# A decoder layer's FFN input: split of g times x1 instead of the normalised x1, with the norm's factor applied to the up result

## The chip, the cores and the metric

The kernel runs on one core of one Trainium2 chip. The metric is the device time of one execution in microseconds (us). TensorE does matrix products, VectorE and ScalarE elementwise work, GpSimd elementwise work too, and SyncE issues most of the transfers between DRAM and the on-chip memory SBUF. Products are accumulated in PSUM, which VectorE and ScalarE read.

## The reference, cut to what matters

One layer of a decoder trunk for 1024 prompt positions and 8 sample positions, model width 1024, in float32. After a mixing part with three branches come the output projection, two norms and a gated FFN with a causal convolution over three positions:

```
x = x + rms_norm(mixed, g_mix_post)              # mixed = sum of gated branches @ w_out
h = rms_norm(x, g_ffn_pre)                       # x here is called x1 below
up = h @ w_up                                    # width 2 * 2816
c = conv_b + sum(up[t - 2 + j] * conv_w[j] for j in 0..2)
gate, val = split(c)
f = (gelu(gate) * val) @ w_down
x = x + rms_norm(f, g_ffn_post)
# rms_norm(x, g) = x * rsqrt(mean(x * x) + 1e-6) * g
# outputs beside x: among others the last rows of up (the new convolution state)
```

## The kernel before

All 1032 positions (1024 + 8) are worked on together, with the model width on the 128 partitions: `trunk[128, 8, 1032]` holds the residual stream as KT = 8 tiles of 128 rows. The positions are cut into NCH = 3 column thirds of CH = 344. A product of full accuracy is made of three products of rounded halves: weights are split into `w_hi` (GpSimd, line 561) and `w_lo` (VectorE, `split_lo`, line 1074), and the inputs into `h_hi` and `h_lo`, and TensorE adds w_lo h_hi, w_hi h_lo and w_hi h_hi. Weight tiles come through two buffers `stage[0]`, `stage[1]` (SyncE, `fetch`, line 389); even tiles use buffer 0 and PSUM `ps[0]`, odd ones buffer 1 and `ps[1]`.

Each engine has its own queue, whose order is written out by hand; engines wait for each other on counting semaphores. The place that the change touches is the join between the output projection and the FFN:

* TensorE computes the last two tiles of the output projection by thirds (`M_PARTS`, from line 1771). ScalarE takes each part out (`m_part_out`), with its square; VectorE adds the squares up (`add_part_squares`), and TensorE sums them over the partitions with a product by ones (`mean_squares`). ScalarE makes the factor from that, Ln and then Exp (`rstd_m`, lines 897 and 899).
* VectorE applies the factor (`residual(c)`, line 1315) and adds x: odd tiles itself (line 1321), even ones are added by GpSimd (line 664). That is x1. ScalarE squares each tile of x1 (`x1_squares`, line 919) into six buffers, TensorE sums the squares (`x1_square_sums`, line 1767), and ScalarE makes the second norm's factor (`rstd_x`).
* VectorE multiplies x1 by g and that factor into `hn` (`ffn_h`, line 1334), ScalarE rounds it into `h_hi` (`h_out`, line 924), and VectorE subtracts for `h_lo` (line 1338).
* VectorE's order is: residual of third 0, split of the first up tile, `ffn_h(0)` with the split of the second up tile inside, residual of thirds 1 and 2, `ffn_h(1)`, `ffn_h(2)`.
* TensorE computes the first pair of up tiles by thirds (line 1812), with the sums of x1's squares of thirds 1 and 2 behind third 0, and then all other tiles with `unit` (line 1484), tile after tile.

When x1 of all thirds is complete, SyncE copies `trunk` to DRAM (`x1_dram`, line 513), since `trunk` is used for the FFN's result; the weight tiles of the second up pair (the loop in lines 514 and 515) are issued on the same queue behind that copy.

In the FFN loops (groups of 8, 7 and 7 pairs of up tiles, each followed by 8 down tiles), ScalarE takes an up tile out of PSUM twice, once as `up` (line 967) and once scaled by the middle convolution weight as `conv` (line 969), and its last ten columns as `tails` (line 968). VectorE adds the two other convolution terms (lines 1364 to 1372). Then follow gelu on ScalarE, the product with the other half (line 1376) and the split into `g_hi` (line 974) and `g_lo` (line 1378).

Of the kernel before, what the change touches and what calls it, by code (L numbers as in the profile page):

```python
# [20 lines left out]
F32 = mybir.dt.float32  # L21
# [3 lines left out]
ALU = mybir.AluOpType  # L25
# [6 lines left out]
def build(nc, x_prompt, x_sample, state_pool, cache_k, cache_v, page_table, state_conv,  # L32
# [99 lines left out]
    with ctx:  # L132

        def sb(name, shape, dt=F32, scope=ctx):
            return scope.enter_context(nc.sbuf_tensor(name, shape, dt))
# [113 lines left out]
        hn = [sb(f"hn{i}", [P, CH], F32, s_res) for i in range(3)]  # L249
        x_sq = [sb(f"x_sq{i}", [P, CH], F32, s_res)[:, :] for i in range(3)]  # L250
# [49 lines left out]
        late = slice(Y_WHOLE * P, T)  # L300
        x1_dram = nc.dram_tensor("x1_scratch", [P, KT, T], F32, kind="Internal").ap()
# [9 lines left out]
        def sem(name):  # L311
# [24 lines left out]
            sq_made, ss_added, xr_in, mr_made, hn_made, hn_hi, h2_made, x1_out, conv_step,  # L336
# [17 lines left out]
            "hn_made", "hn_hi", "h2_made", "x1_out", "conv_step", "gelu_made", "gv_made",  # L354
# [327 lines left out]
        def _(act):  # L682
# [218 lines left out]
            LN_ORDER = [("m", 0), ("x1", 0), ("m", 1), ("m", 2), ("x1", 1), ("x1", 2)]  # L901
# [5 lines left out]
            def rstd_x(c):  # L907
                act.wait_ge(sx_used, (c + 1) * KT)
                rstd_of(c, rx_made, LN_ORDER.index(("x1", c)) + 1, ps[1][:, c, :])

            def x1_squares(c, first, end):
                for k in range(first, end):
                    j = c * KT + k
                    act.wait_ge(x1_odd if k % 2 else x1_even, c * (KT // 2) + k // 2 + 1)
                    if j >= len(x_sq):
                        act.wait_ge(sx_used, j + 1 - len(x_sq))
                    else:
                        act.wait_ge(ss_added, SUMS0)
                    A(x_sq[j % len(x_sq)], trunk[:, k, cols[c]], ACT.Square).then_inc(xsq_made, 1)

            def h_out(c):
                for k in range(KT):
                    act.wait_ge(hn_made, c * KT + k + 1)
                    A(h_hi[:, k, cols[c]], hn[(c * KT + k) % 3][:, :], ACT.Copy).then_inc(hn_hi, 1)
# [16 lines left out]
            x1_squares(0, 0, KT // 2)  # L941
            m_part_out(3)
            x1_squares(0, KT // 2, KT)
            rstd_x(0)
            rstd_m(1)
            m_part_out(4)
            h_out(0)
            m_part_out(5)
            x1_squares(1, 0, len(x_sq))
            rstd_m(2)  # L950
            x1_squares(1, len(x_sq), KT)
            x1_squares(2, 0, len(x_sq) - 1)
            rstd_x(1)
            x1_squares(2, len(x_sq) - 1, KT)
            h_out(1)
            rstd_x(2)
            h_out(2)
# [110 lines left out]
        def _(dve):  # L1068
# [242 lines left out]
            def residual(c):  # L1311

                dve.wait_ge(rm_made, c + 1)
                for k in range(KT):
                    V.tensor_tensor(trunk[:, k, cols[c]], trunk[:, k, cols[c]], rstd[:, cols[c]], ALU.mult
                                    ).then_inc(mr_made, 1)
                    if c == 0 and k == 1:
                        dve.wait_ge(xg_sb, len(XT_GROUPS))
                    if k % 2:
                        dve.wait_ge(mr_made, c * KT + k + 1)  # L1320
                        V.tensor_tensor(trunk[:, k, cols[c]], trunk[:, k, cols[c]], x_t[:, k, cols[c]], ALU.add
                                        ).then_inc(x1_odd, 1)

            def ffn_h(c):

                dve.wait_ge(rx_made, c + 1)
                for k in range(KT + 1):
                    j = c * KT + k
                    if c == 0 and k == KT // 2:
                        split_lo(1, U_UP[0] + 1)  # L1330
                    if k < KT:
                        if j >= 3:
                            dve.wait_ge(h2_made, j - 2)
                        V.scalar_tensor_tensor(hn[j % 3][:, :], trunk[:, k, cols[c]], g_ffn[:, k:k + 1],  # L1334
                                               rstd[:, cols[c]], ALU.mult, ALU.mult).then_inc(hn_made, 1)
                    if k > 0:
                        dve.wait_ge(hn_hi, j)
                        V.tensor_tensor(h_lo[:, k - 1, cols[c]], hn[(j - 1) % 3][:, :],
                                        h_hi[:, k - 1, cols[c]].bitcast(F32), ALU.subtract).then_inc(h2_made, 1)

            add_part_squares(0)
            residual(0)
            add_part_squares(1)
            split_lo(0, U_UP[0])
            ffn_h(0)
            add_part_squares(2)
            residual(1)
            residual(2)
            ffn_h(1)
            ffn_h(2)  # L1350
# [114 lines left out]
        def _(pe):  # L1465
# [298 lines left out]
            def x1_square_sums(c):  # L1764
                for k in range(KT):
                    pe.wait_ge(xsq_made, c * KT + k + 1)
                    M(ps[1][:, c, :], ones[:, :], x_sq[(c * KT + k) % len(x_sq)], start=(k == 0), stop=(k == KT - 1),
                      skip_group_check=True).then_inc(sx_used, 1)

            pe.wait_ge(xr_in, 32)  # L1770
            for n, (u, c) in enumerate(M_PARTS):
# [31 lines left out]
            pe.wait_ge(w_lo_made, U_UP[0] + 4)  # L1803
            for c in range(NCH):
                order = [(k, par) for k in range(KT) for par in range(2)]
                if c == NCH - 1:
                    order = [(k, par) for par in range(2) for k in range(KT)]
                for k, par in order:
                    pe.wait_ge(h2_made, c * KT + k + 1)
                    x_hi, x_lo = hs[k]  # L1810
                    for n, (w, x) in enumerate(((w_lo, x_hi), (w_hi, x_lo), (w_hi, x_hi))):
                        t = M(ps[par][:, c, :], w[par][:, k, :], x[:, cols[c]], start=(k == 0 and n == 0),
                              stop=(k == KT - 1 and n == 2), skip_group_check=True)
                    if c == NCH - 1 and k == KT - 1:
                        t.then_inc(unit_done, 1)
                if c == 0:
                    mean_squares(2)
                    x1_square_sums(1)
                    x1_square_sums(2)
# [134 lines left out]
```

## Time and profile before

| what | us |
|---|---|
| median of 3 runs (lowest, highest) | 1868.93 (1868.17, 1869.82) |
| the profiled execution | 1867.63 |
| its span, first to last instruction | 1865.9 |
| TensorE busy in the span | 1817.3 |
| VectorE busy | 826.0 |
| ScalarE busy | 559.3 |
| GpSimd busy | 276.7 |

Times on a timeline are counted from the span's start. PE is a product on TensorE, PEld its weight load, DVE VectorE, ACT ScalarE, POOL GpSimd and SP SyncE. A product's duration overlaps the next one's, so the step from start to start is what counts for TensorE. An instruction of VectorE or ScalarE that follows another one starts a little before that one's end. The join described above lies between 1040 and 1110 us.

### The profile page before, as it was taken

The page shows a single profiled execution, that of the slowest core. Times are in us where ns is not written, and L with a number is a line of the kernel's source. Part 1 is how long each engine was busy: PE and PEld are TensorE (multiplying, and loading weights), DVE is VectorE, ACT ScalarE, POOL GpSimd, SP SyncE. Part 2 cuts the span into 40 slices and gives each one's busy share as a digit, 9 for nine tenths or more (in the row PEclk, how much of TensorE's full clock was granted, in tenths as well). Part 3 has the DMA queues.
Part 4 walks back from the last instruction along what each step waited for, and adds up shares of the span by engine and source line. Part 5 has one row for each costly group of instructions (what it writes and reads, how often), then busy time and mean ns, then how long its engine had stood idle before and what let it go on. Part 6 is the DMA issues. An engine that isn't in the chain of part 4 may idle for free.

```text
span 1865.9 us, 28821 instructions
## 1 busy us (share of the span) xinstructions
PE 1817.3 (97%) x11113; PEld 1722.3 (92%) x11113; DVE 826.0 (44%) x1079; ACT 559.3 (30%) x882; POOL 276.7 (15%) x321
## 2 busy tenths in 40 slices
PE   6999999999999999999999999999999999999998
PEld 6878787879699899999999879999999999999997
DVE  5565657575334423232242584442134442344436
ACT  5565757471100100000032452221022220122224
POOL 1121212120133211111110220000000010100002
PEclk9999999999999999999999999999999999999999
DMA  5202020205411111111131031111111111111312
GB/s 166 69 24 68 23 68 23 68 23 175 119 44 47 34 51 51 57 34 41 49 137 57 12 137 45 46 54 47 45 45 45 44 40 52 45 45 51 134 31 97
DMA packets 162283, 113.74 MB, mean 61 GB/s; under 512 B 5389, under 2 KB 152213, under 8 KB 161947
## 3 DMA queue, kind: packets, MB, share of 16 engines
q1 hardware_dynamic: 161035, 108.34, 19.5%
q10 hardware_dynamic: 1200, 4.75, 0.7%
q8 instruction: 31, 0.51, 0.1%
q14 instruction: 17, 0.14, 0.0%
HBM read 95.86 MB, written 13.40 MB: 59 GB/s over the span
## 4 chain that ended last, share of the span: by engine, by line
PE 87%; ACT 5%; DVE 4%; issue 2%; DMA 1%; SPq 0%; ACTq 0%; POOL 0%; DVEq 0%; POOLq 0%
PE ps L1484 67%; PE ps L1494 10%; PE misc L1576 3%; PE misc L1470 1%; ACT zl L736 1%; ACT zl L741 1%; PE ps L1750 1%; PE ps L1560 1%; ACT att L753 1%; PE ps L1561 1%; PE ps L1564 1%; PE ps L1566 1%; DVE hn L1334 1%; PE ps L1470 0%; DMA kv_pg<-in_cache_v 0%
## 5 line engine op out<-in xcount | busy, mean ns | idle before, releaser
L1074 DVE TENSOR_TENSOR w_lo<-stage,w_hi 128x1024 fp32r<-128x1024 f32 x148 | 198.4, 1341 | 579.6 <-POOL w_hi L561 579.2
L1484 PE MATMUL ps<-h_hi,w_lo 128*128 128x344 f32 x1896 | 404.2, 322 | 0.8 <-DVE y_lo L1272 0.8
L1484 PE MATMUL ps<-h_lo,w_hi 128*128 128x344 f32 x1896 | 402.8, 321 | 0.0
L1484 PE MATMUL ps<-h_hi,w_hi 128*128 128x344 f32 x1896 | 400.7, 320 | 0.0
L561 POOL TENSOR_SCALAR w_hi<-stage 128x1024 fp32r<-128x1024 f32 x148 | 158.4, 1070 | 1263.1 <-PE ps L1484 1059.6
L1484 PEld LDWEIGHTS ps<-h_hi,w_lo 128*128 128x128 f32 x1896 | 319.5, 188 | 2.9 <-issue 1.4
L1484 PEld LDWEIGHTS ps<-h_lo,w_hi 128*128 128x128 f32 x1896 | 321.2, 189 | 0.0
L1484 PEld LDWEIGHTS ps<-h_hi,w_hi 128*128 128x128 f32 x1896 | 316.3, 188 | 0.0
L967 ACT ACTIVATE up<-ps 128x1032 f32<-128x1032 f32 x44 | 45.5, 1034 | 354.6 <-PE ps L1484 352.9
L1494 PE MATMUL ps<-h_hi,w_lo 128*128 128x344 f32 x408 | 136.7, 335 | 0.0
L1494 PE MATMUL ps<-h_lo,w_hi 128*128 128x344 f32 x408 | 131.0, 321 | 0.0
L1494 PE MATMUL ps<-h_hi,w_hi 128*128 128x344 f32 x408 | 130.7, 320 | 0.0
L838 ACT ACTIVATE gate<-ps 128x1032 f32<-128x1032 f32 x24 | 24.8, 1033 | 352.9 <-PE ps L1484 352.9
L1484 PE MATMUL ps<-g_hi,w_lo 128*128 128x344 f32 x486 | 103.6, 321 | 1.3 <-DVE g_lo L1378 1.3
L1484 PE MATMUL ps<-g_lo,w_hi 128*128 128x344 f32 x486 | 103.2, 320 | 0.0
L1484 PE MATMUL ps<-g_hi,w_hi 128*128 128x344 f32 x486 | 102.6, 319 | 0.0
L1576 PE MATMUL misc<-att,v_tok 128*128 128x128 f32 (+2 forms) x192 | 80.8, 503 | 5.0 <-ACT att L753 4.9
L604 POOL TENSOR_SCALAR s_hi<-sums 128x128 fp32r<-128x128 f32 (+2 forms) x96 | 52.5, 546 | 222.7 <-DVE sums L1161 125.7
L1484 PEld LDWEIGHTS ps<-g_hi,w_lo 128*128 128x128 f32 x486 | 81.4, 188 | 1.9 <-DVE g_lo L1378 1.9
L1484 PEld LDWEIGHTS ps<-g_lo,w_hi 128*128 128x128 f32 x486 | 82.2, 189 | 0.0
L1484 PEld LDWEIGHTS ps<-g_hi,w_hi 128*128 128x128 f32 x486 | 81.0, 188 | 0.0
L1494 PEld LDWEIGHTS ps<-h_hi,w_lo 128*128 128x128 f32 x408 | 76.9, 188 | 2.5 <-issue 0.2
(269 smaller groups left out, 2521.1 us busy)
## 6 DMA issues: line engine op xcount, KB each, us to landing
stage<-in_w_in SPq DMA_DIRECT2D x48, 512.0 KB, 3.8
stage<-in_w_up SPq DMA_DIRECT2D x44, 512.0 KB, 3.8
stage<-in_w_down SPq DMA_DIRECT2D x16, 448.0 KB, 3.4
stage<-in_w_branch SPq DMA_DIRECT2D x24, 256.0 KB, 2.7
x_scratch<-trunk SPq DMA_DIRECT2D x1, 4128.0 KB, 12.6
x_back<-x_scratch SPq DMA_DIRECT2D x1, 4128.0 KB, 13.0
x_tok<-in_x_prompt SPq DMA_DIRECT2D x8, 512.0 KB, 8.3
kv_pg<-in_cache_k SPq DMA_DIRECT2D x16, 256.0 KB, 3.6
```

What stands on the lines that cost most here:

```text
L561: nc.gpsimd.tensor_scalar(w_hi[par][:, :, :], stage[par][:, :, :], 1.0, 0.0, ALU.mult, ALU.add).then_inc(w_hi_made, 1)
L604: nc.gpsimd.tensor_scalar(s_hi[c % 4][:, 0:W], sums[c % 2][:, 0:W], 1.0, 0.0, ALU.mult, ALU.add).then_inc(hi_ready, 1)
L736: A(zl[c % 4][:, 0:W], z_bank[c][:, 0:W], ACT.Abs, bias=bias_p[:, hh:hh + 1]).then_inc(abs_made, 1)
L741: A(t, t, ACT.Exp, scale=-1.0).then_inc(e_made, 1)
L753: A(att[c % 2][:, 0:W], z_bank[c][:, 0:W], ACT.Exp, bias=bias_p[:, hh:hh + 1]).then_inc(att_ready, 1)
L838: A(chunks(gate[k][:, :]), ps[0], ACT.Sigmoid).then_inc(ps_free[0], 1)
L967: A(chunks(up[k][:, :]), ps[k], ACT.Copy)
L1074: V.tensor_tensor(w_lo[par][:, :, :], stage[par][:, :, :], w_hi[par][:, :, :].bitcast(F32), ALU.subtract).then_inc(w_lo_made, 1)
L1334: V.scalar_tensor_tensor(hn[j % 3][:, :], trunk[:, k, cols[c]], g_ffn[:, k:k + 1], rstd[:, cols[c]], ALU.mult, ALU.mult).then_inc(hn_made, 1)
L1484: last = M(ps[par][:, c, :], w[par][:, k, :], x[:, c * CH:(c + 1) * CH], start=(k == 0 and s == 0), stop=(k == n - 1 and s == 2))
L1494: t = M(out, w[par][:, i // 3, :], x[:, c * CH:(c + 1) * CH], start=(i == 0), stop=(i == n - 1), skip_group_check=True)
L1576: M(misc[:, q0:q0 + W], v_tok[:, kb, :], att[c % 2][:, 0:W], start=top, stop=last, skip_group_check=True).then_inc(pv_done, 1)
```

## The change

* VectorE's `ffn_input(c)` takes the place of `residual(c)` and `ffn_h(c)`: behind each multiplication and addition of a tile of x1 it makes `h_lo` of the tile two places back, as g times x1 minus `h_hi`. The squares of the second part are added inside third 0, behind tile 5. The split of the first up tile comes behind all of third 0, that of the second one behind the addition of the last parts' squares.
* ScalarE's `x1_use` makes `h_hi` as the rounded g times x1 (no factor), and then the square, tile by tile; there are eight buffers of squares instead of six, and no `hn`.
* TensorE sums the squares into `misc` instead of `ps[1]`; the sums of third 0 leave the last part of the output projection, and the sums of third c come behind the first up pair's products of third c (those of third 2 between the end of the even and of the odd tile). In third 0 all products of the even tile come first, then a mean square, then those of the odd tile.
* In the FFN loops VectorE takes the up tile out of PSUM, multiplied by the second norm's factor; ScalarE makes `tails` and the scaled `conv` from `up` in SBUF instead of PSUM.

```diff
+            def x1_use(c, first, end):
                 for k in range(first, end):
                     j = c * KT + k
                     act.wait_ge(x1_odd if k % 2 else x1_even, c * (KT // 2) + k // 2 + 1)
+                    A(h_hi[:, k, cols[c]], trunk[:, k, cols[c]], ACT.Copy, scale=g_ffn[:, k:k + 1]).then_inc(hn_hi, 1)
                     if j >= len(x_sq):
-                        act.wait_ge(sx_used, j + 1 - len(x_sq))
+                        act.wait_ge(sx_used, j - len(x_sq) + 1)
                     else:
                         act.wait_ge(ss_added, SUMS0)
                     A(x_sq[j % len(x_sq)], trunk[:, k, cols[c]], ACT.Square).then_inc(xsq_made, 1)
...
             rstd_m(0)
+            x1_use(0, 0, 2)
             m_part_out(3)
+            x1_use(0, 2, 5)
+            m_part_out(4)
+            x1_use(0, 5, 7)
+            rstd_m(1)
+            x1_use(0, 7, KT)
+            m_part_out(5)
+            rstd_m(2)
+            x1_use(1, 0, 5)
             rstd_x(0)
+            x1_use(1, 5, KT)
+            x1_use(2, 0, 5)
             rstd_x(1)
+            x1_use(2, 5, KT)
             rstd_x(2)
...
-                        act.wait_ge(unit_done, j * 2 + (U_UP[g] + k + 1))
-                        A(chunks(up[k][:, :]), ps[k], ACT.Copy)
-                        A(tails[:, f, :].rearrange("p o t -> p (o t)"), last_cols(k, TAIL), ACT.Copy)
-                        A(chunks(conv[k][:, :]), ps[k], ACT.Identity, bias=conv_par[:, 3, f],
-                          scale=conv_par[:, 2, f]).then_inc(ps_free[k], 1)
+                        act.wait_ge(ps_free[k], j + freed(f"up{g}", k, 1))
+                        A(tails[:, f, :].rearrange("p o t -> p (o t)"), up[k][:, T - TAIL:T], ACT.Copy)
+                        A(conv[k][:, :], up[k][:, :], ACT.Identity, bias=conv_par[:, 3, f],
+                          scale=conv_par[:, 2, f]).then_inc(up_scaled, 1)
...
+            def ffn_input(c):
                 dve.wait_ge(rm_made, c + 1)
+                for k in range(KT + 2):
                     if k < KT:
+                        V.tensor_tensor(trunk[:, k, cols[c]], trunk[:, k, cols[c]], rstd[:, cols[c]], ALU.mult
+                                        ).then_inc(mr_made, 1)
+                        if c == 0 and k == 1:
+                            dve.wait_ge(xg_sb, len(XT_GROUPS))
+                        if k % 2:
+                            dve.wait_ge(mr_made, c * KT + k + 1)
+                            V.tensor_tensor(trunk[:, k, cols[c]], trunk[:, k, cols[c]], x_t[:, k, cols[c]], ALU.add
+                                            ).then_inc(x1_odd, 1)
+                    if k > 1:
+                        dve.wait_ge(hn_hi, c * KT + k - 1)
+                        V.scalar_tensor_tensor(h_lo[:, k - 2, cols[c]], trunk[:, k - 2, cols[c]], g_ffn[:, k - 2:k - 1],
+                                               h_hi[:, k - 2, cols[c]].bitcast(F32), ALU.mult, ALU.subtract
+                                               ).then_inc(h2_made, 1)
+                    if c == 0 and k == 5:
+                        add_part_squares(1)
             add_part_squares(0)
+            ffn_input(0)
             split_lo(0, U_UP[0])
             add_part_squares(2)
+            split_lo(1, U_UP[0] + 1)
+            ffn_input(1)
+            ffn_input(2)
...
+                        dve.wait_ge(unit_done, j * 2 + (U_UP[g] + k + 1))
+                        dve.wait_ge(rx_made, NCH)
+                        V.tensor_tensor(chunks(x[:, :]), ps[k], chunks(rstd), ALU.mult).then_inc(ps_free[k], 1)
                         split_lo(k, j * 2 + (U_UP[g] + k + 2))
-                        dve.wait_ge(ps_free[k], j + freed(f"up{g}", k, 1))
+                        dve.wait_ge(up_scaled, j * 2 + (2 * f0 + k + 1))
...
                 if n == len(M_PARTS) - 1:
-                    x1_square_sums(0)
                     mean_squares(1)
...
+            for par in range(2):
+                pe.wait_ge(w_lo_made, U_UP[0] + par + 3)
+                for k in range(KT):
+                    up_products(0, k, par)
+                if par == 0:
                     mean_squares(2)
+            x1_square_sums(0)
+            for k in range(KT):
+                for par in range(2):
+                    up_products(1, k, par)
+            x1_square_sums(1)
+            for k in range(5):
+                for par in range(2):
+                    up_products(2, k, par)
+            pe.wait_ge(rx_made, 1)
+            for k in range(5, KT):
+                up_products(2, k, 0)
+            x1_square_sums(2)
+            for k in range(5, KT):
+                up_products(2, k, 1)
```

`up_products(c, k, par)` waits for `h_lo` of tile k in third c and issues the three products of that tile.

## Rows read from the trace of the kernel before

**Rows 1.** The page's first part: busy time, share of the span, instructions.
```profile
PE 1817.3 (97%) x11113; PEld 1722.3 (92%) x11113; DVE 826.0 (44%) x1079; ACT 559.3 (30%) x882; POOL 276.7 (15%) x321
```
**Rows 2.** Windows view: length, each engine's busy time, granted clock, DMA share, GB/s.
```profile
1060.00:1064.66 4.66, 0.05 (x2) 0.00 (x1) 3.81 (x7) 2.17 (x6) 1.04 (x1) 0.98 0.01 4
1064.66:1074.00 9.34, 9.34 (x49) 9.28 (x50) 9.04 (x18) 3.97 (x9) 2.26 (x2) 0.83 0.00 0
1074.00:1088.00 14.00, 11.56 (x36) 6.00 (x35) 13.72 (x23) 8.55 (x20) 6.70 (x6) 1.00 0.09 38
```
**Rows 3.** Timeline of TensorE: start, us, instruction, idle time before and its releaser.
```profile
1064.66 0.66 PE L1812 MATMUL ps<-h_hi,w_lo 128*128 128x344 f32 x1 [4.61 <-DVE w_lo L1074]
...
1106.31 0.64 PE L1484 MATMUL ps<-h_hi,w_lo 128*128 128x344 f32 x3
```
**Rows 4.** The chain of waits: start, us, engine, tile, line, instructions merged.
```profile
1052.96 4.64 PE ps L1767 x16
...
1106.47 409.21 PE ps L1484 x2592
```
**Rows 5.** Timeline of VectorE.
```profile
1044.66 0.94 DVE L1315 TENSOR_TENSOR trunk<-trunk,work 128x344 f32<-128x344 f32 x2 [5.68 <-ACT work L899]
...
1046.69 0.93 DVE L1315 TENSOR_TENSOR trunk<-trunk,work 128x344 f32<-128x344 f32 x2
...
1061.56 0.56 DVE L1334 SCALAR_TENSOR_TENSOR hn<-trunk,par_t,work 128x344 f32<-128x344 f32 x1
1062.05 0.50 DVE L1338 TENSOR_TENSOR h_lo<-hn,h_hi 128x344 fp32r<-128x344 f32 x1
...
1063.39 1.21 DVE L1074 TENSOR_TENSOR w_lo<-stage,w_hi 128x1024 fp32r<-128x1024 f32 x1
...
1068.83 1.14 DVE L1308 TENSOR_TENSOR work<-work,m_sq 128x344 f32<-128x344 f32 x2
...
1103.98 1.23 DVE L1074 TENSOR_TENSOR w_lo<-stage,w_hi 128x1024 fp32r<-128x1024 f32 x1 [0.99 <-POOL w_hi L561]
...
1106.32 0.22 DVE L1366 SCALAR_TENSOR_TENSOR conv<-conv_st,par_t,conv 128x8 f32<-128x8 f32 x1
...
1107.76 1.01 DVE L1372 SCALAR_TENSOR_TENSOR conv<-conv_st,par_t,conv 128x8 f32<-128x8 f32 x1
```
**Rows 6.** Timeline of GpSimd.
```profile
1102.90 1.05 POOL L561 TENSOR_SCALAR w_hi<-stage 128x1024 fp32r<-128x1024 f32 x1 [17.31 <-PE ps L1812]
1106.67 2.08 POOL L561 TENSOR_SCALAR w_hi<-stage 128x1024 fp32r<-128x1024 f32 x1 [2.72 <-PE ps L1812]
```
**Rows 7.** SyncE's issues on the timeline, and in the DMA view us to landing.
```profile
1086.05 0.34 SPq L513 DMA_DIRECT2D x_scratch<-trunk  x1
1086.73 34.16 SPq L389 DMA_DIRECT2D stage<-in_w_up  x5
...
x_scratch<-trunk SPq DMA_DIRECT2D x1, 4128.0 KB, 12.6
...
stage<-in_w_up SPq DMA_DIRECT2D x1, 512.0 KB, 14.7
```
**Rows 8.** Timeline of ScalarE: the two steps of a factor.
```profile
1043.56 0.55 ACT L897 ACTIVATE work<-ps,eps 128x344 f32<-128x344 f32 x1 [0.36 <-PE ps L1761]
1044.13 0.49 ACT L899 ACTIVATE work<-work 128x344 f32<-128x344 f32 x1
```
**Rows 9.** One line's durations (min/median/max ns); timelines before the second group's down tiles.
```profile
L1394 DVE TENSOR_TENSOR trunk<-ps,trunk x14: 1232/1233/1235, 1526.7 to 1819.6; 128x1032 f32 x14
...
1515.71 1.03 ACT L967 ACTIVATE up<-ps 128x1032 f32<-128x1032 f32 x1 [9.16 <-PE ps L1484]
...
1516.95 1.23 DVE L1074 TENSOR_TENSOR w_lo<-stage,w_hi 128x1024 fp32r<-128x1024 f32 x1 [7.38 <-POOL w_hi L561]
...
1522.34 1.07 ACT L974 ACTIVATE g_hi<-conv 128x1032 f32 x1 [3.47 <-DVE conv L1376]
...
1524.86 0.74 PE L1484 MATMUL ps<-g_hi,w_lo 128*128 128x344 f32 x3 [0.67 <-DVE g_lo L1378]
```

More of the change, by code:

```diff
@@ L248, in build @@
         x_t = sb("x_t", [P, KT, T], F32, s_res)
-        hn = [sb(f"hn{i}", [P, CH], F32, s_res) for i in range(3)]
-        x_sq = [sb(f"x_sq{i}", [P, CH], F32, s_res)[:, :] for i in range(3)]
+        x_sq = [sb(f"x_sq{i}", [P, CH], F32, s_res)[:, :] for i in range(5)]
         x_sq += [work[2][:, i * CH:(i + 1) * CH] for i in range(NCH)]
@@ L300, in build @@
         late = slice(Y_WHOLE * P, T)
+        sx_bank = [misc[:, i * 512:i * 512 + CH] for i in range(2)]
         x1_dram = nc.dram_tensor("x1_scratch", [P, KT, T], F32, kind="Internal").ap()
@@ L335, in build @@
             pool_edge, pool_pre, pool_d, ya_ps, y_hi_made, mix_made, yb_made, mhi_made, m_split,
-            sq_made, ss_added, xr_in, mr_made, hn_made, hn_hi, h2_made, x1_out, conv_step,
+            sq_made, ss_added, xr_in, mr_made, hn_hi, h2_made, up_scaled, x1_out, conv_step,
             gelu_made, gv_made, g_hi_made, g_made, tail_ps, tail_sb, x1r_in, yr_made, yt_ps,
@@ L353, in build @@
             "mix_made", "yb_made", "mhi_made", "m_split", "sq_made", "ss_added", "xr_in", "mr_made",
-            "hn_made", "hn_hi", "h2_made", "x1_out", "conv_step", "gelu_made", "gv_made",
+            "hn_hi", "h2_made", "up_scaled", "x1_out", "conv_step", "gelu_made", "gv_made",
             "g_hi_made", "g_made", "tail_ps", "tail_sb", "x1r_in", "yr_made", "yt_ps", "yt_left",
@@ L899, in rstd_of @@
                 A(rstd[:, cols[c]], rstd[:, cols[c]], ACT.Exp, scale=-0.5).then_inc(made, 1)
-            LN_ORDER = [("m", 0), ("x1", 0), ("m", 1), ("m", 2), ("x1", 1), ("x1", 2)]
+            LN_ORDER = [("m", 0), ("m", 1), ("m", 2), ("x1", 0), ("x1", 1), ("x1", 2)]
             def rstd_m(c):
@@ L908, in rstd_x @@
                 act.wait_ge(sx_used, (c + 1) * KT)
-                rstd_of(c, rx_made, LN_ORDER.index(("x1", c)) + 1, ps[1][:, c, :])
-            def x1_squares(c, first, end):
+                rstd_of(c, rx_made, LN_ORDER.index(("x1", c)) + 1, sx_bank[c % 2])
+            def x1_use(c, first, end):
                 for k in range(first, end):
@@ L919, in x1_squares @@
                     A(x_sq[j % len(x_sq)], trunk[:, k, cols[c]], ACT.Square).then_inc(xsq_made, 1)
[L921 to L924, printed above, removed]
             with act.Fori(0, KT // 2 - 2) as i:
@@ L940, in _ @@
             rstd_m(0)
-            x1_squares(0, 0, KT // 2)
+            x1_use(0, 0, 2)
             m_part_out(3)
-            x1_squares(0, KT // 2, KT)
-            rstd_x(0)
[L945 to L952, printed above, removed]
+            x1_use(0, 2, 5)
[6 more added lines that the diff above has]
+            x1_use(1, 0, 5)
+            rstd_x(0)
+            x1_use(1, 5, KT)
+            x1_use(2, 0, 5)
             rstd_x(1)
-            x1_squares(2, len(x_sq) - 1, KT)
-            h_out(1)
+            x1_use(2, 5, KT)
             rstd_x(2)
-            h_out(2)
             for g, (f0, size) in enumerate(FFN_GROUPS):
@@ L1309, in add_part_squares @@
                                     ).then_inc(ss_added, 1)
-            def residual(c):
+            def ffn_input(c):
                 dve.wait_ge(rm_made, c + 1)
[L1314 to L1330, printed above, removed]
-                    if k < KT:
[L1332 to L1339, printed above, removed]
+                for k in range(KT + 2):
+                    if k < KT:
+                        V.tensor_tensor(trunk[:, k, cols[c]], trunk[:, k, cols[c]], rstd[:, cols[c]], ALU.mult
[13 more added lines that the diff above has]
+                        add_part_squares(1)
@@ L1341, in _ @@
             add_part_squares(0)
-            residual(0)
-            add_part_squares(1)
+            ffn_input(0)
             split_lo(0, U_UP[0])
-            ffn_h(0)
             add_part_squares(2)
[L1347 to L1350, printed above, removed]
+            split_lo(1, U_UP[0] + 1)
+            ffn_input(1)
+            ffn_input(2)
             dve.wait_ge(ssm_ps, NCH)
@@ L1765, in x1_square_sums @@
                 for k in range(KT):
-                    pe.wait_ge(xsq_made, c * KT + k + 1)
-                    M(ps[1][:, c, :], ones[:, :], x_sq[(c * KT + k) % len(x_sq)], start=(k == 0), stop=(k == KT - 1),
+                    i = c * KT + k
+                    pe.wait_ge(xsq_made, i + 1)
+                    M(sx_bank[c % 2], ones[:, :], x_sq[i % len(x_sq)], start=(k == 0), stop=(k == KT - 1),
                       skip_group_check=True).then_inc(sx_used, 1)
@@ L1800, in _, with up_products @@
                     mean_squares(0)
[L1803 to L1816, printed above, removed]
-                    mean_squares(2)
-                    x1_square_sums(1)
-                    x1_square_sums(2)
+            def up_products(c, k, par):
+                pe.wait_ge(h2_made, c * KT + k + 1)
+                x_hi, x_lo = hs[k]
+                for n, (w, x) in enumerate(((w_lo, x_hi), (w_hi, x_lo), (w_hi, x_hi))):
+                    t = M(ps[par][:, c, :], w[par][:, k, :], x[:, cols[c]], start=(k == 0 and n == 0),
+                          stop=(k == KT - 1 and n == 2), skip_group_check=True)
+                if c == NCH - 1 and k == KT - 1:
+                    t.then_inc(unit_done, 1)
+            for par in range(2):
[3 more added lines that the diff above has]
+                if par == 0:
+                    mean_squares(2)
+            x1_square_sums(0)
[12 more added lines that the diff above has]
+                up_products(2, k, 1)
             for g, (f0, size) in enumerate(FFN_GROUPS):
```

## The prediction

> **What bounds the kernel now.** I read the page first: TensorE is busy 97% of the span [rows 1], so time can only come from the few places where it stands idle, runs at a lower clock or does extra work. The windows view of the join between the output projection and the FFN shows such a place: in 1060 to 1064.66 TensorE does nothing, in 1064.66 to 1074 it is granted 0.83 of its clock, and in 1074 to 1088 it has 11.56 us of work while VectorE is busy 13.72 of 14 [rows 2]. The timeline gives the reason: the first product of the up projection waits 4.61 us for the low half of its weights, w_lo, which VectorE makes only after the first norm's work [rows 3]. From 1106.31 on the chain of waits is TensorE alone, 2592 products in 409.21 us, 0.158 us each [rows 3, 4]. So this change is priced by one date: when the second pair of up tiles starts, 1106.31 before.
>
> **What TensorE gains, and why that doesn't settle it.** The products and the 24 sums of squares are the same in number; one sum is two passes, 8 take 4.64 us [rows 4]. The sums of column third 0 (a "third" is 344 of 1032 columns) leave the last part of the output projection and follow the first up products. All 24 sums still lie between that projection and the second pair.
>
> **VectorE, third 0.** It starts at 1044.66 as before. A pair of tiles (two multiplications, one addition, GpSimd's addition of the even tile beside it) took 2.03 us there, 1044.66 to 1046.69 [rows 5]. From the second pair on, two new instructions for h_lo come in; by the step from one instruction of that size to the next, 0.49 us, they add 0.98 [rows 5]: 3.0 us a pair. The bounds: if they hid GpSimd's hold wholly, three steps of 0.43 (two multiplications end in 0.94) and two of 0.49 would give 2.27; if they stretch other waits by 0.1 each, 3.2. I take 3.0, since an 8-column VectorE step of 0.22 took 1.01 us while GpSimd was writing w_hi, and that w_hi took 2.08 instead of 1.05 because VectorE had begun before it [rows 5, 6]: two such instructions don't run together here. The Trainium skill, page "SBUF — State Buffer", section "SBUF: two separate sides", says that VectorE with two SBUF inputs and GpSimd lock a shared port pair for a whole instruction, the other being fully blocked; the trace agrees (1.01 for 0.22), and the rule speaks against placing h_lo beside GpSimd's additions. By the rule a pair is 3.0; without it 2.27.
>
> So: pairs 0 to 2 end at 1052.7; the two additions of squares now stand there, 1.1 us [rows 5]: 1053.8; last pair 1056.8; the two h_lo left over, 1.0: 1057.8. GpSimd's two w_hi splits of 1.05 fall into this stretch, each holding VectorE for about 0.9: 1059.6. w_lo then takes 1.2 [rows 5]: 1060.8. TensorE restarts at 1060.9, 3.8 us earlier than 1064.66. It must wait a little too in its last output part for the mean square that these additions feed (to 1053.9); 0.6 for it and 12 products of 0.158 end at 1056.4, so it idles 4.5 us. After 4.61 us idle the clock was at its lower level, 1.2 GHz instead of 2.4, and 0.83 over 9.34 us is 1.6 us lost [rows 2, 3]; I expect the same here, 1.5 us.
>
> **Third 1, the new waits.** VectorE adds squares (1.1), splits the other w_lo (1.2) and begins third 1 at 1063.1. Two waits then hold it, both ending in the order of ScalarE's queue. First, ScalarE has the factor of m's last third ahead of the first h_hi of third 1; it needs a mean square that TensorE sums after the first 24 up products: 1060.9 + 3.8 + 1.5 + 0.6 = 1066.8; Ln and Exp 1.1 [rows 8], h_hi 0.5, with the semaphores 1068.6. Secondly the square behind that h_hi needs a buffer that TensorE frees with its first sum, after the other 24 products: 1066.8 + 3.8 + 0.6 = 1071.2; square and next h_hi bring 1072.3. Only then does the second h_lo run, and behind it in VectorE's queue stand all further multiplications. From 1072.3: 0.5, two pairs 6.0, two h_lo 1.0: third 1 ends at 1079.8.
>
> **Third 2, and the date that decides.** Pair 2.0, two pairs 6.0, and the last pair up to its addition 2.5: x1 is complete at about 1090.4, against 1086.05 before, when all residuals ran ahead of the h_lo work [rows 7]. SyncE waits for exactly that before it copies x1 to DRAM, and issues the second pair's up tile behind the copy on its queue; the copy took 12.6 us, and the tile, issued at 1086.73, landed 14.7 later, 1101.4 [rows 7]. That is 15.4 us after x1. w_hi and w_lo follow: from the start of w_hi at 1102.90 to the end of w_lo 2.3 us [rows 5, 6]. Before, GpSimd wasn't waiting for this tile: TensorE still read the buffer, and set 1106.31. With the change, TensorE finishes earlier: restart 1060.9, 1.5 for the clock, 144 products 22.7, 24 sums 13.9, a mean square 0.6, and some 0.2 of waits give 1099.8. The tile lands at 1105.8; 0.2 for the semaphores and 2.3 more make the second pair start at 1108.4. The first pair's eviction (needs the last factor, two 0.5 steps after the sums at 1098.4, then 1.23) is over by 1101 and hides. So 2.1 us later than before, after 8.6 us of idling, which by the same rows as above costs the lower clock once more: 1.5.
>
> **The FFN loops.** Each of the 44 evictions moves from ScalarE (1.03) to VectorE: a factor read from PSUM with an SBUF operand, 128x1032, is 1.23 on that engine, 1.232 to 1.235 over 14 of them [rows 9]. In the loop TensorE takes 72 x 0.158 = 11.4 us a tile and VectorE's longest stretch, from 1515.71 to 1524.8, is 9.1 [rows 9], so this is hidden. At the two changes from up to down in groups of 7 tiles TensorE waits 0.67 for g_lo [rows 9]; before, w_lo's end at 1518.2 let the convolution begin; the new path (1.23, then the scaling on ScalarE, 1.07 for a copy of that width, and three hops of 0.1) ends at 1518.4, so 0.4 in all. The first group has one more K tile in front, 1.4 us, and stays hidden. Bounds 0 and 1.0.
>
> **Sum.** 2.1 + 1.5 + 0.4 = 4.0 on the profiled execution's 1867.63 (span 1865.9 and 1.73 around it): 1871.6. The three runs' median of 1868.93 is 1.3 above that execution; I forecast 1872.9 for the median.
>
> **Rivals.**
> 1. The lower clock doesn't come at the first restart (4.5 us idle is close to the 4.61 seen). Then both waits end 1.5 earlier, x1 is complete at 1088.9, the second pair starts at 1106.9, and the sum is 0.6 + 1.5 + 0.4 = 2.5: 1871.4.
> 2. The other side, faster. VectorE and GpSimd run side by side, 2.27 a pair. Third 0 ends 2.2 earlier and the splits hide too: w_lo at 1056.8, TensorE idles 1.6 and keeps its clock. Mean square 1061.3, h_hi 1063.1, first sum 1065.7, second h_hi 1066.8. Third 1's products end at 1077.2, and its first sum frees the buffer for third 2 at 1077.8; x1 is complete at about 1083.6. The tile lands at 1099, and w_lo could end at 1101.6. TensorE finishes at 1094.3 and idles 7 us; with 1.5 for the clock the change is -4.7 + 1.5 + 0.4 = -2.8: 1866.1. It decides where x1 is complete before 1084; each us earlier is one more. That the rows of one lock [rows 5, 6] would not hold for h_lo is all that speaks for it. A copy that didn't hold the tile back would lead here as well: second pair after the eviction and w_lo at 1102.3, -4.0 + 0.4 = -3.6.
> 3. More waits: a pair of 3.2 in all places moves x1 to about 1092, the sum to 5.6: 1874.5; a further 1 for the loops gives 1875.5.
> 4. The scaled eviction becomes the bound in the loops, 0.2 at each of 44 tiles, 8.8 us: 1877.7. The 2.2 us left of 11.4 per tile speak against it.
>
> **How the numbers follow.** Forecast 0.42, rival 1 0.25, rival 2 0.15, rival 3 0.14, rival 4 0.04. What a measurement can tell from no change is about 0.2%, 3.7 us: the border of slower is 1872.7, and the forecast stands just on it, so its chance is halved between same and slower. Slower: 0.21 + 0.05 of rival 1 + 0.14 + 0.04 = 0.44; faster: most of rival 2, 0.12; same 0.44. The range from 1866 to 1876.5 takes in the bounds of a pair's cost and of the loops; the forecast's own is 1870.5 to 1875.
>
> **What would show it.** Right: x1's copy issued at 1089 to 1092; TensorE idle some 8 us with w_lo (behind w_hi and the landing) as releaser before the second pair, and half clock after it; VectorE waiting twice in third 1 for h_hi; pairs of 3 us. Wrong: a copy before 1086, or a first w_hi of the second pair that again waits for TensorE.

## The result, and the profile after

| | median (us) | lowest to highest | runs |
|---|---|---|---|
| before | 1868.64 | 1866.43 to 1869.82 | 7 |
| after | 1873.19 | 1871.67 to 1876.8 | 7 |

The ratio over all executions is 1.0029, with a 95% interval of 1.0019 to 1.0039; on the medians the kernel after is 4.6 us slower. The seven executions of the kernel after differ by 5 us, and the longest (1876.8) has the lowest mean granted clock, 0.991, where the shortest (1871.67) has 0.996. The profiled execution of the kernel after took 1872.76 (1867.63 before), its span is 1871.0 (1865.9 before). So its span is 5.1 us longer, and the sum below is made against that.

The page's first part has the same order as before. TensorE's work is unchanged, 1817.5 busy against 1817.3; VectorE gained 47 us and ScalarE lost 35, and neither is near its limit [rows 1].

```profile
PE 1817.5 (97%) x11113; PEld 1726.5 (92%) x11113; DVE 873.1 (47%) x1099; ACT 524.1 (28%) x838; POOL 276.4 (15%) x321
```

So, as before, the time lies where TensorE stands or runs at the lower clock. The timeline of TensorE shows three such places: the restart after the output projection (before: [rows 3], at 1064.66), the second pair of up tiles (before: 1106.31, with no idle time ahead of it), and the change from up to down tiles (before: [rows 9], at 1524.86).

```profile
1060.49 0.43 PE L1794 MATMUL ps<-h_hi,w_lo 128*128 128x344 f32 x1 [3.99 <-DVE w_lo L1069]
...
1107.81 1.22 PE L1470 MATMUL ps<-h_hi,w_lo 128*128 128x344 f32 x3 [8.37 <-DVE w_lo L1069]
...
1529.21 0.74 PE L1470 MATMUL ps<-g_hi,w_lo 128*128 128x344 f32 x3 [1.22 <-DVE g_lo L1364]
```

The restart comes 4.2 us earlier than before, and the second pair comes 1.5 us later all the same, after 8.37 us in which TensorE did nothing. The windows view has the clock on both sides of each idle stretch (columns as in [rows 2]: length, busy time of PE, PEld, DVE, ACT and POOL, granted clock, DMA share, GB/s).

```profile
1056.50:1060.49 3.99, 0.01 (x1) 0.00 (x0) 3.99 (x6) 2.46 (x6) 1.47 (x2) 1.00 0.00 0
1060.49:1070.00 9.51, 9.51 (x49) 9.31 (x50) 5.95 (x10) 1.51 (x3) 2.05 (x2) 0.82 0.01 2
...
1099.50:1107.80 8.30, 0.00 (x0) 0.00 (x0) 2.32 (x3) 2.35 (x3) 1.85 (x2) 0.67 0.72 190
1107.80:1113.00 5.20, 5.19 (x19) 5.19 (x20) 5.19 (x6) 0.49 (x2) 0.79 (x1) 0.54 0.34 101
```

After 3.99 us idle the clock is 0.82 over 9.51 us, so 1.7 us of work are lost. In the 8.37 us of idling at the second pair it is 0.67 already, and in the 5.20 us of work behind them 0.54: 2.4 us lost, nearly the whole stretch at 1.2 GHz.

The chain of waits tells what set 1107.81 (columns as in [rows 4]). From bottom to top: TensorE waited for w_lo, that for w_hi, that for the transfer of the weight tile. The transfer was issued behind the copy of x1 (L513), and that came when VectorE had done the last addition of x1 (L1317). Above it stands a pair of tiles on VectorE, from one h_lo to the next but one.

```profile
1084.45 0.49 DVE h_lo L1321
1084.93 0.43 DVE trunk L1311
1085.36 0.49 DVE h_lo L1321
1085.85 1.15 DVE trunk L1311
1087.03 0.52 DVE trunk L1317
1087.55 0.49 DVE h_lo L1321
...
1090.14 0.53 DVE trunk L1317
...
1090.74 0.34 SPq L513
...
1091.42 13.68 DMA stage<-in_w_up
...
1105.38 1.05 POOL w_hi L561
1106.45 1.24 DVE w_lo L1069
...
1107.81 411.68 PE ps L1470 x2592
```

The pair takes 1087.55 - 1084.45 = 3.10 us. Of its two multiplications one takes 0.43 and the other, beside GpSimd's addition, 1.15. The copy is issued at 1090.74 (1086.05 before, [rows 7]), and TensorE's next 2592 products, up to the last up tile of the second group, take 411.68 instead of 409.21 [rows 4]. The chain before counts from 1106.47; from the first product at 1106.31 it is 409.37, so the lower clock cost 2.3 us.

### The profile page after: what moved, and what is told of

Read it like the earlier page. It is cut to its first block, busy times and chain, and to the rows that moved or that the text cites. A ratio compares the mean times of both kernels' runs of the same rounds, so it can differ in the third digit from the quotient of the medians.

```text
span 1871.0 us, 28861 instructions
## 1 busy us (share of the span) xinstructions
PE 1817.5 (97%) x11113; PEld 1726.5 (92%) x11113; DVE 873.1 (47%) x1099; ACT 524.1 (28%) x838; POOL 276.4 (15%) x321
## 4 chain that ended last, share of the span: by engine, by line
PE 86%; ACT 5%; DVE 4%; issue 2%; DMA 2%; SPq 0%; POOL 0%; ACTq 0%; DVEq 0%; POOLq 0%
PE ps L1470 67%; PE ps L1480 9%; PE misc L1562 3%; PE misc L1456 1%; ACT zl L736 1%; ACT zl L741 1%; PE ps L1736 1%; DVE trunk L1311 1%; ACT att L753 1%; PE ps L1546 1%; DMA stage<-in_w_up 1%; PE ps L1547 1%; DVE h_lo L1321 1%; PE ps L1456 1%; PE ps L1550 1%
## 5 line engine op out<-in xcount | busy, mean ns | idle before, releaser
L1470 PEld LDWEIGHTS ps<-h_hi,w_lo 128*128 128x128 f32 x1896 | 319.9, 188 | 11.5 <-issue 10.1
L1346 DVE TENSOR_TENSOR up<-ps,work 128x1032 f32<-128x1032 f32 x44 | 54.2, 1233 | 172.1 <-PE ps L1470 166.1
L963 ACT ACTIVATE tails<-up 128x10 f32 x44 | 9.3, 211 | 398.8 <-DVE up L1346 398.8
## 6 DMA issues: line engine op xcount, KB each, us to landing
x_back<-x_scratch SPq DMA_DIRECT2D x1, 4128.0 KB, 12.9
```

The source lines that it names most:

```text
L1346: V.tensor_tensor(chunks(x[:, :]), ps[k], chunks(rstd), ALU.mult).then_inc(ps_free[k], 1)
L1470: last = M(ps[par][:, c, :], w[par][:, k, :], x[:, c * CH:(c + 1) * CH], start=(k == 0 and s == 0), stop=(k == n - 1 and s == 2))
```

## The experiments

All were run together with the kernel before, in two batches: e1 to e4 beside a median of 1868.71 before, e5 to e8 beside 1869.75. Ratios are to those (after's is to 1868.64); they take in all executions (5 of e5, 11 of each other experiment) and are not the quotient of the medians, from which they differ by up to 0.0009, 1.7 us. To place the dates of kernels with different starts, the table counts from the first multiplication of third 0 (1044.66 before, 1044.45 after). The fourth column is the distance between the second and the third; the last but one is the time from the second up pair to the first down tile. The dates of a kernel come from one profiled execution. Those of e2, e5 and e7 took 3.8, 1.6 and 2.6 us more than their medians, but they also come to this first multiplication later than the others, at 1049.52, 1046.99 and 1046.73, so most of that lies ahead of the dates in the table.

| kernel | copy of x1 issued | second up pair starts | copy to second pair | second pair to first down tile | median, ratio [95%] |
|---|---|---|---|---|---|
| before | 41.39 | 61.65 | 20.26 | 159.13 | |
| after | 46.29 | 63.36 | 17.08 | 161.40 | 1873.19, 1.0029 |
| e1 | 46.28 | 57.42 | 11.15 | 160.74 | 1867.12, 0.9992 [0.9983, 1.0001] |
| e2 | 41.40 | 61.67 | 20.27 | 159.14 | 1869.21, 1.0003 [0.9994, 1.0012] |
| e3 | 41.41 | 61.67 | 20.26 | 159.14 | 1869.84, 1.0008 [0.9999, 1.0017] |
| e4 | 46.18 | 63.32 | 17.14 | 159.24 | 1870.19, 1.0017 [1.0008, 1.0026] |
| e5 | 42.11 | 52.86 | 10.75 | 159.24 | 1861.37, 0.9956 [0.9942, 0.9970] |
| e6 | 42.11 | 59.23 | 17.12 | 161.18 | 1868.88, 1.0004 [0.9995, 1.0013] |
| e7 | 46.21 | 63.33 | 17.12 | 161.87 | 1872.87, 1.0023 [1.0014, 1.0033] |
| e8 | 45.13 | 62.24 | 17.11 | 161.61 | 1873.04, 1.0025 [1.0016, 1.0034] |

**e1: the second pair's tiles are fetched ahead of the copy.** The kernel after, with the transfers of the pair's two weight tiles taken out from behind x1's copy on SyncE's queue.

```diff
+                    up_tiles(1)
...
-                with sp.Fori(1 if g == 0 else 0, size) as j:
+                with sp.Fori(2 if g == 0 else 0, size) as j:
```

> The changed kernel, with the second up pair's two weight tiles issued ahead of the copy of x1 to DRAM (order on SyncE's queue alone). Theory (the second pair waits for a tile that lands behind the copy): the tiles land some 30 us early, so the second pair starts when the first pair's eviction (ends at 1100.5) and w_lo (1.2) are done, at about 1101.8 instead of 1107.8; TensorE then idles 2.3 us instead of 8.4 and the 10.2 us at the lower clock don't come (2.4 us). Change against the changed kernel about -8.4: 1864.8, that is some 4 below the kernel before. Rival (what costs is the eviction on VectorE in the 44 tiles of the FFN loops): the time stays at 1873, or loses at most the clock's part.

The copy is issued when it was (46.28), and the second pair starts 5.9 us earlier. Its date, on the timeline of TensorE of this kernel, and the clock around it, in the windows view:

```profile
1101.76 1.08 PE L1471 MATMUL ps<-h_hi,w_lo 128*128 128x344 f32 x3 [2.44 <-DVE w_lo L1070]
```
```profile
1099.31:1101.76 2.45, 0.01 (x2) 0.01 (x1) 2.31 (x2) 2.29 (x3) 1.05 (x1) 1.00 0.50 216
1101.76:1106.00 4.24, 4.24 (x17) 4.24 (x18) 3.93 (x6) 0.13 (x1) 0.00 (x0) 0.60 0.42 124
```

The median is 1.6 us below that of before, where after's is 4.6 above it: 6.1 us gained on the medians. So the place of the tile behind the copy, together with the later copy, is what held the second pair. The Trainium skill, page "DMA: Bandwidth & Descriptors", section "Two DMAs through the same engine are not ordered", says that within one queue of one DMA engine descriptors start in order but are pipelined. The trace of the kernel after fits that: issued 0.68 us behind the copy, the tile landed 13.68 us later, and 3.8 is the median landing of the 44 tiles of its kind. When its descriptors started, and whether the copy held it by its place in the queue or by taking the bandwidth, no run here shows.

What failed is the size: 1864.8 was expected and 1867.1 came. The clock was to stay up over so short a pause; after 2.44 us idle it was 0.60 over 4.24 us, 1.7 us lost.

**e2: the same edit in the kernel before.**

> The kernel before with the same two tiles issued ahead of the copy of x1. Theory: nothing to gain there, since TensorE's own work set the second pair's start (1106.31) and the tile had landed at 1101.4: 1868.6, within 1. Rival (the copy held both kernels back): 3 or more faster.

No change, as expected, and the second pair keeps its date to 0.02 us. The same transfer behind the same copy cost nothing there, because TensorE itself came to the second pair at 61.65. The gain of e1 belongs to the change.

**e3: the loop part alone, in the kernel before.** VectorE takes the up tile out, multiplied by the factor, and ScalarE scales from SBUF. The input stays normalised, so the second norm's factor is applied twice.

```diff
-                        act.wait_ge(unit_done, j * 2 + (U_UP[g] + k + 1))
-                        A(chunks(up[k][:, :]), ps[k], ACT.Copy)
...
+                        A(conv[k][:, :], up[k][:, :], ACT.Identity, bias=conv_par[:, 3, f],
+                          scale=conv_par[:, 2, f]).then_inc(up_scaled, 1)
...
+                        V.tensor_tensor(chunks(x[:, :]), ps[k], chunks(rstd), ALU.mult).then_inc(ps_free[k], 1)
```

> The kernel before with only the change's FFN loops: VectorE takes the up tile out of PSUM times the second norm's factor, ScalarE scales from SBUF. The input is still the normalised x1, so the factor is applied twice. Theory: the 44 evictions hide, and only the two changes from up to down tiles cost, 0.55 us each as the changed kernel's trace shows (waits of 1.22 instead of 0.67): 1868.6 + 1.1 = 1869.7. Rival (the loops carry the loss): 1873.

The join keeps all its dates. TensorE waits at the change from up to down for 1.22 us as in the kernel after, instead of 0.67 [rows 9]; here is one of the two places on its timeline.

```profile
1525.98 0.74 PE L1486 MATMUL ps<-g_hi,w_lo 128*128 128x344 f32 x3 [1.22 <-DVE g_lo L1380]
```

So the loops cost 2 x 0.55 = 1.1 us and nothing for each of the 44 tiles. The median, 1.1 higher, agrees, though its interval still touches no change.

**e4: TensorE is kept at work in the pause.** The kernel after with 50 products behind the first up pair, into a PSUM bank that nobody reads.

```diff
+            pe.wait_ge(rx_made, 2)
+            for k in range(50):
+                M(sx_bank[1], neg_tri[:, :], h_hi[:, k % KT, cols[0]], start=True, stop=True, skip_group_check=True)
```

> The changed kernel with 50 products of 128x344 that nothing reads, put on TensorE behind the first up pair, where it idles 8.4 us; they take 7.9 us and end before the second pair can start. Theory (of the loss, the part beside the later tile is the lower clock after that idling, 10.2 us at half speed of which 4.8 fall on work): the clock stays up and 2.4 us come back: 1870.8. Rival (the clock is a bystander, or falls for another reason): 1873.2 or more.

Timeline of TensorE, and the window of the second pair in this kernel:

```profile
1099.29 8.10 PE L1821 MATMUL misc<-h_hi,neg_tri 128*128 128x344 f32 x50
1107.77 0.74 PE L1470 MATMUL ps<-h_hi,w_lo 128*128 128x344 f32 x3 [0.37 <-DVE w_lo L1069]
```
```profile
1107.77:1113.00 5.23, 5.23 (x33) 5.23 (x34) 5.22 (x6) 0.54 (x2) 0.78 (x1) 1.00 0.36 103
```

The second pair starts when it did in the kernel after, but the clock is 1.00 (0.54 there over 1107.80 to 1113.00), and 33 products are done in the time in which 19 were. The median is 1.5 us above that of before (1870.8 was expected, 1870.19 came). 161.40 becomes 159.24, as before the change: the lower clock after the pause cost 2.2 us, and the pause itself, not something in the second pair, brought it about.

**e5: all at once.** e1's edit, and three that remove the waits on the way to x1's end. GpSimd's two splits come between tiles of third 0, and the first w_lo behind tile 5. ScalarE makes h_hi three tiles ahead of the squares in thirds 1 and 2. In the first pair of the loop, the split of the second pair's tile comes ahead of the eviction.

```diff
+                    up_tiles(1)
...
-                    if c == 0:
-                        for j in range(2):
+                    if c == 0 and k >= KT - 4:
+                        j = (k - KT + 4) // 2
...
-                for k in range(first, end):
+                for k in range(first, end + lag):
...
-                    if c == 0 and k == 5:
+                    if c == 0 and k == 3:
                         add_part_squares(1)
+                    if c == 0 and k == 5:
+                        split_lo(0, U_UP[0])
...
+                        if first and k == 0:
+                            split_lo(k, U_UP[0] + 2)
```

> The changed kernel with four orders changed: the second pair's tiles ahead of x1's copy; its even w_lo ahead of the first eviction; the first up tile's w_hi and w_lo inside third 0 (the squares' addition two tiles earlier); in thirds 1 and 2 ScalarE's square three tiles behind its h_hi. Theory (the join is a chain of queue orders, and no engine's work bounds it): TensorE restarts at 1055.6 without idling, VectorE waits for no h_hi, the second pair starts at about 1097 instead of 1107.8, and the two stretches of lower clock go: -11 - 2.4 on 1873.2, 1859.7. Rival (the tiles-first run gave only 6 of 8.4 since something else, as the FFN loops, takes the rest): about 1866.

The median is 8.4 us below that of the kernel before, where after's is 4.6 above it: 12.9 us apart, and the interval of the ratio lies below 1: faster than both. x1 is complete 4.2 us earlier than in the kernel after, and the second pair starts 8.8 us earlier than before the change. Two views of this kernel: the windows, and the end of the chain ahead of the second pair.

```profile
1057.00:1062.00 5.00, 3.39 (x20) 2.81 (x18) 4.97 (x8) 2.18 (x6) 2.91 (x2) 1.00 0.38 107
1062.00:1070.00 8.00, 7.12 (x37) 5.88 (x38) 7.45 (x13) 4.64 (x10) 2.33 (x2) 1.00 0.22 66
...
1098.76:1099.84 1.08, 0.00 (x0) 0.00 (x0) 1.03 (x1) 0.99 (x1) 0.89 (x1) 1.00 0.64 183
1099.84:1106.00 6.16, 6.16 (x39) 6.16 (x40) 4.63 (x6) 2.01 (x4) 0.16 (x1) 1.00 0.29 85
```
```profile
1097.38 0.56 ACT work L898
...
1097.96 0.50 ACT work L900
...
1098.56 1.25 DVE up L1354
...
1099.84 15.27 PE ps L1483 x95
```

The clock is 1.00 in every one of these stretches. 1859.7 was expected and 1861.37 came: the second pair's date fits (about 1097 expected; 52.86 is 1097.3 on the timeline of the kernel after), but TensorE does idle, 0.53 us at its restart and 1.14 us for h_lo within third 0, and VectorE still waits for h_hi twice, 0.33 and 0.28 us. What is late next is no longer a transfer but the last factor: TensorE's sums, ScalarE's two steps and the first eviction, with 1.08 us of idle time.

**e6: e5 without the tiles ahead of the copy and without the early split of the second pair's tile.**

> The same without the tiles ahead of the copy and without w_lo ahead of the eviction: only the orders of ScalarE, VectorE and GpSimd in the join. Theory (the second pair starts 17.1 after x1 is complete, whatever TensorE does): x1 is complete at 1085.4 instead of 1090.7, the second pair starts at 1102.5 to 1103.2, TensorE still idles 8 us before it and runs at the lower clock after: 1868.6. Rival (TensorE's own work counts): it ends its first pair some 4 earlier and needs no second lower clock: 1864.

Timeline of TensorE and the window behind it:

```profile
1104.09 1.23 PE L1475 MATMUL ps<-h_hi,w_lo 128*128 128x344 f32 x3 [7.46 <-DVE w_lo L1073]
```
```profile
1104.09:1109.00 4.91, 4.91 (x19) 4.91 (x20) 4.90 (x6) 0.21 (x2) 0.77 (x1) 0.56 0.37 107
```

As expected. The copy comes 4.2 us earlier than in the kernel after, and the second pair 4.1 earlier: copy to second pair is 17.1, as in after, e4, e7 and e8, whose idle time and clock differ. TensorE now idles 7.46 us, and the lower clock is back at 0.56. Of the 12.9 us between after and e5, 7.5 (1868.88 - 1861.37) are those two edits; by the table's dates it is 59.23 - 52.86 = 6.4 for the start of the second pair and 161.18 - 159.24 = 1.9 for the clock, 8.3 in all.

**e7: only h_hi ahead of the squares.** The kernel after with e5's order on ScalarE and nothing else.

```diff
-                for k in range(first, end):
+                for k in range(first, end + lag):
+                    if k < KT:
+                        act.wait_ge(x1_odd if k % 2 else x1_even, c * (KT // 2) + k // 2 + 1)
+                        A(h_hi[:, k, cols[c]], trunk[:, k, cols[c]], ACT.Copy, scale=g_ffn[:, k:k + 1]).then_inc(hn_hi, 1)
+                    k -= lag
```

> The changed kernel with only ScalarE's squares three tiles behind its h_hi in thirds 1 and 2. Theory: VectorE's second wait in third 1 (2.2 us for h_hi) goes, x1 is complete 2.2 earlier (1088.5) and the second pair starts 2.2 earlier: 1871.0. Rival (the wait is slack, since TensorE's products of third 1 bound the stretch anyway): 1873.

A miss: 1871.0 was expected and 1872.87 came. The copy keeps its date to 0.08 us, and the median is 3.1 us above that of before, with an interval that takes in after's 4.6. In the kernel after, VectorE's timeline has these two waits in third 1:

```profile
1068.28 0.58 DVE L1321 SCALAR_TENSOR_TENSOR h_lo<-trunk,par_t,h_hi 128x344 fp32r<-128x344 f32 x1 [3.22 <-ACT h_hi L916]
...
1072.05 0.58 DVE L1321 SCALAR_TENSOR_TENSOR h_lo<-trunk,par_t,h_hi 128x344 fp32r<-128x344 f32 x1 [2.21 <-ACT h_hi L916]
```

In e7 (whose timeline starts 2.3 us later) the same view shows:

```profile
1071.45 0.58 DVE L1325 SCALAR_TENSOR_TENSOR h_lo<-trunk,par_t,h_hi 128x344 fp32r<-128x344 f32 x1 [4.11 <-ACT h_hi L916]
1072.93 0.57 DVE L1325 SCALAR_TENSOR_TENSOR h_lo<-trunk,par_t,h_hi 128x344 fp32r<-128x344 f32 x1
...
1079.84 0.58 DVE L1325 SCALAR_TENSOR_TENSOR h_lo<-trunk,par_t,h_hi 128x344 fp32r<-128x344 f32 x1 [0.75 <-ACT h_hi L916]
1080.69 0.58 DVE L1325 SCALAR_TENSOR_TENSOR h_lo<-trunk,par_t,h_hi 128x344 fp32r<-128x344 f32 x1 [0.28 <-ACT h_hi L916]
1081.54 0.58 DVE L1325 SCALAR_TENSOR_TENSOR h_lo<-trunk,par_t,h_hi 128x344 fp32r<-128x344 f32 x1 [0.28 <-ACT h_hi L916]
```

And on ScalarE's timeline in e7, the second norm's factor of third 0:

```profile
1078.26 0.55 ACT L897 ACTIVATE work<-misc,eps 128x344 f32<-128x344 f32 x1 [2.08 <-PE misc L1758]
```

The second wait is gone, as meant: the second h_lo runs 1.48 us after the first. But the first wait grew to 4.11, and 1.31 us came in at the third's end, where h_hi now stands behind the second norm's factor and the held-back squares on ScalarE. That factor itself waited 2.08 us for TensorE's sums, so the rival is right in part: TensorE's work bounds the end of the stretch, by way of the order of ScalarE's queue. Third 1 ends 35.31 us from the first multiplication, 35.28 in the kernel after. The first wait grew because the clock was low for longer after the same idle time of 4.00 us: from the restart to the mean square behind the first 24 products it is 6.31 us, 5.43 in the kernel after. Why it was, this run doesn't show. With the clock of the kernel after, third 1 would have ended some 0.9 us earlier, an estimate from that difference; the other 1.3 of the 2.2 us came back at the third's end.

**e8: GpSimd adds nothing.** VectorE does all additions of x, and GpSimd only the splits.

```diff
-                for k in range(0, KT, 2):
-                    pool.wait_ge(mr_made, c * KT + k + 1)
-                    nc.gpsimd.tensor_tensor(trunk[:, k, cols[c]], trunk[:, k, cols[c]], x_t[:, k, cols[c]], ALU.add
...
+                        V.tensor_tensor(trunk[:, k, cols[c]], trunk[:, k, cols[c]], x_t[:, k, cols[c]], ALU.add
+                                        ).then_inc(x1_odd if k % 2 else x1_even, 1)
```

> The changed kernel with x's even tiles added by VectorE too, so that GpSimd does nothing beside the h_lo work. Theory (VectorE and GpSimd don't run together, so GpSimd's additions cost VectorE about 0.9 each): a pair is 2.7 instead of 3.1, x1 is complete some 3 earlier, the second pair starts at about 1104.7: 1870. Rival (they run side by side): 12 additions more on VectorE, 0.43 each, x1 up to 4 later: 1876.

VectorE's timeline in third 0 and, in the last line, in third 2:

```profile
1046.91 0.51 DVE L1306 TENSOR_TENSOR trunk<-trunk,work 128x344 f32<-128x344 f32 x1
1047.34 0.57 DVE L1310 SCALAR_TENSOR_TENSOR h_lo<-trunk,par_t,h_hi 128x344 fp32r<-128x344 f32 x1
1047.83 0.51 DVE L1317 TENSOR_TENSOR trunk<-trunk,x_t 128x344 f32<-128x344 f32 x1
1048.26 0.51 DVE L1306 TENSOR_TENSOR trunk<-trunk,work 128x344 f32<-128x344 f32 x1
...
1083.56 0.58 DVE L1310 SCALAR_TENSOR_TENSOR h_lo<-trunk,par_t,h_hi 128x344 fp32r<-128x344 f32 x1 [0.85 <-ACT h_hi L911]
```

One tile takes 1.35 us, a pair 2.70, though VectorE issues one addition more; no multiplication takes over 0.52. In the kernel after, by the steps from start to start in the chain above, the multiplication beside GpSimd's addition takes 1.18 instead of 0.43 and the addition behind it 0.52 instead of 0.43. So GpSimd's addition costs VectorE 0.84 and saves it one addition of 0.43: 0.41, the difference of the pairs (3.10 - 2.70). That half of the expectation held; the other half, a copy some 3 us earlier and 1870 in all, did not: the copy came 1.16 earlier and the time was 1873.04, since waits for h_hi (3.26 and 2.33, and a new one of 0.85) stand in for what the pairs save.

## Why the prediction was right, and where its sizes were off

The forecast of 1872.9 for the median met 1873.19, and the mechanism is the one that it named; that the total met so closely is in part luck, as the terms show.

* **Dates up to x1, right.** Restart 1060.9 forecast, 1060.49 measured; its releaser w_lo, and the lower clock after the idle time, as forecast (0.82 over 9.51 us). The two waits of VectorE in third 1 end at 1068.3 and 1072.05 (1068.6 and 1072.3). Third 1 ends at 1079.7 (1079.8), x1 at 1090.7 (about 1090.4; the forecast's own steps add up to 1090.3). A pair takes 3.10 (3.0); e8 shows that GpSimd's addition is in it, by its hold on VectorE. Rival 1, whose clock doesn't fall, and rival 2's pair of 2.27 are out.
* **The second pair, 2.1 forecast, 1.5 measured.** The second pair started at 1107.81 (1108.4). TensorE finished the first pair at 1107.81 - 8.37 = 1099.4 (1099.8), and the chain copy, tile, w_hi, w_lo set the start. The tile landed 13.7 after its issue, not 14.7. e4, e6, e7 and e8 show that this chain and no other sets the date: 17.1 from copy to second pair in each, whatever TensorE does. The tail end of rival 2, a tile not held back by the copy, was put at 1102.3; e1 gives 1101.76.
* **The clock at the second pair, 1.5 forecast, 2.3 to 2.4 measured.** This is the first mis-sized term: I took the loss after 4.6 us of idle time for one of 8.6. The loss was 1.7 us after 2.44 (e1), 1.7 after 3.99 (after, first restart), 2.2 after 7.46 (e6), 2.4 after 8.37 (after), and 2.2 came back when TensorE had work (e4). But it doesn't follow from the idle time alone: e7 lost 2.7 after the same 7.46 us as e6 (161.87 - 159.13 in the table), and 2.7 after 4.00 at its first restart.
* **The loops, 0.4 forecast, 1.1 measured.** The eviction on VectorE takes 1.23 as forecast and hides, which puts rival 4 out (e3). At the change from up to down ScalarE's scaling takes 1.25 from SBUF; I had 1.07, of a plain copy. And `tails`, which I had left out, stands ahead of it on ScalarE. The chain at this place in the kernel after:

```profile
1519.51 1.24 DVE up L1346
...
1521.04 1.26 ACT conv L964
...
1525.32 1.25 DVE conv L1362
1526.69 1.07 ACT g_hi L969
1527.92 1.25 DVE g_lo L1364
1529.21 230.53 PE ps L1470 x1458
```

From the eviction's end at 1520.75 to the scaling's start lie 0.29, for `tails` and the semaphores, where I had a hop of 0.1. So `tails` adds 0.19 and the scaling 1.26 - 1.07 = 0.19 to the forecast. Here the measured 1.1 lies outside the forecast's own bounds of 0 and 1.0. The wait grew by 1.22 - 0.67 = 0.55, 0.35 more than the 0.2 forecast for each of the two changes, which these two terms, 0.38 together, about make up.

The sum measured is 1.5 + 2.4 + 1.1 = 5.0, against 5.1 in the spans and 4.0 forecast. Two terms that were too small (by 0.9 and 0.7) and one too large (by 0.6) left the sum 1.0 too small; and the median stood 0.4 above the profiled execution, not 1.3 as before, which by chance made up for most of that.

How much of the 12.9 us between after and e5 each of the three edits on the way to x1 brings by itself stays open: e6 runs them together (the copy 4.2 us earlier), and only that of e7 was run alone, where the copy kept its date.

## What to carry to other kernels

When a step is moved ahead of another, look for what the other fed: here VectorE made the first products' input sooner and x1's end later, and a large store that waited for x1 stood ahead of a small, urgent load on the same queue. Put such a load ahead of the store (6 us for one moved line), and price an idle TensorE twice, by the time it stands and by the products it then does at half clock. A wait that is taken out of one queue shows its worth only if what ends it isn't due to come later on the same queue (in e7 1.3 of the 2.2 us came back there).

## What the hardware showed that I had not expected

* The granted clock fell to half after TensorE had idled 2.44 us with a full clock before it (e1), and not after 1.08 us (e5). After the same idle time of 4.0 us the loss was 1.7 us in the kernel after (0.82 over 9.51) and larger in e7, whose window reads:

```profile
1062.78:1072.00 9.22, 9.22 (x41) 9.02 (x42) 4.97 (x9) 2.10 (x5) 2.04 (x2) 0.71 0.01 2
```

  That is 9.22 x 0.29 = 2.7 us for an idle time that reads the same, so an estimate of this loss from one other place is good to about 1 us.
* ScalarE's scaling with a bias took 1.25 us on 128x1032 from SBUF, over 44 of them 1246 to 1255 ns:

```profile
L964 ACT ACTIVATE conv<-up,par_t x44: 1246/1252/1255, 1100.8 to 1761.3; 128x1032 f32<-128x1032 f32 x44
```
